# Reordering DVE's reads of the projection banks against its masks, with a larger bank pool, in a hybrid decoder layer

### What does this kernel compute?

```python
h = layer_norm(concatenate([meta, x]), ln_emb_g, ln_emb_b)
z = h @ w_in + b_in                                   # (T, 12800)
xr, gr, q, k, v, ga, mg = split(z)
# branch A: conv, gated linear recurrence, output projection
hr  = rg_lru(causal_depthwise_conv(xr, conv_w, conv_b), w_ra, b_ra, w_ri, b_ri, lam)
y_a = (hr * silu(gr)) @ w_rnn_out
# branch B: rotary q/k, window of 128 with sinks and meta tokens, 32 query heads on 4 key heads
o   = sliding_window_sink_attention(rope(q, pos), rope(k, pos), v, sinks)
y_b = (o * silu(ga)) @ w_attn_out
g   = sigmoid(mg)
out = (g[..., :D] * y_a + g[..., D:] * y_b) @ w_o + b_o
return layer_norm(ALPHA * h + out, ln_g, ln_b)[:, N_META:]
# rope: x1, x2 = halves of a head -> [x1*cos - x2*sin, x2*cos + x1*sin]
```

### Which lines change?

DVE's rotary work on a Q or K chunk is split into three parts: two multiplications for each of the chunk's two banks, placed right behind the group that fills the bank, and the subtraction and the addition at the end. `pump()` comes behind the bank's reading, so in DVE's order the reading of a Q bank or a gate bank stands ahead of the masks that `pump()` adds. Banks are taken by least recent use, from larger pools: five banks for the first groups of pass 0, all eight of them at the start of pass 1, and banks 0, 1, 6 and 7 until the first attention item. The turning of the second pass's embeddings on TensorE (`emb_turn`) moves behind the `y` tile of its step, and the output projection waits for the merged tiles one by one and by half instead of for the last one.

```diff
@@ -70,7 +70,9 @@
         self.last_group = {}
         self.nth = {}
         self.zpool = [0, 1, 2]
-        self.zc = self.sc = self.wc = self.mc = 0
+        self.used = [0] * 8
+        self.clock = 0
+        self.sc = self.wc = 0
         self.in_slot = [None] * RING
         for ps in range(2):
             self.one(ps)
@@ -78,16 +80,23 @@
     def add(self, *step):
         self.steps.append(step)
 
+    def use(self, b):
+        self.clock += 1
+        self.used[b] = self.clock
+
     def z(self, key, tile=None):
-        self.zc += 1
-        self.bank[key] = self.zpool[self.zc % len(self.zpool)]
+        b = min(self.zpool, key=lambda i: self.used[i])
+        self.use(b)
+        self.bank[key] = b
         if tile is not None:
             self.last_group[tile] = key
         self.add("z", key, tile)
 
     def s(self, key):
         self.sc += 1
-        self.bank[key] = 3 + self.sc % 3
+        b = 3 + self.sc % 3
+        self.use(b)
+        self.bank[key] = b
 
     def w(self, tile, wide=False):
         i = self.wc % RING
@@ -106,10 +115,12 @@
         self.number("move", key)
         self.add("move", key)
 
-    def rope(self, *key):
-        self.number("rope", key)
-        self.add("rope", key)
-        self.move(key)
+    def rope(self, key, part):
+        if part == 0:
+            self.number("rope", key)
+        self.add("rope", key, part)
+        if part == 2:
+            self.move(key)
 
     def one(self, ps):
         items = []
@@ -136,8 +147,9 @@
         def q_chunk(kh, p, c):
             for a in range(2):
                 self.z((ps, "q", kh, p, c, a), (ps, "q", kh, p, a))
+                self.rope((ps, "q", kh, p, c), a)
                 pump()
-            self.rope(ps, "q", kh, p, c)
+            self.rope((ps, "q", kh, p, c), 2)
 
         def k_tiles():
             for a in range(2):
@@ -146,14 +158,15 @@
         def k_chunk(c):
             for a in range(2):
                 self.z((ps, "k", c, a), (ps, "k", a))
-                pump()
-            self.rope(ps, "k", c)
+                self.rope((ps, "k", c), a)
+            self.rope((ps, "k", c), 2)
 
         def v_block(b):
             self.z((ps, "v", b), (ps, "v"))
             self.add("v", (ps, "v", b))
 
         def early(kh, n):
+            self.zpool = [0, 1]
             if n < 8:
                 self.add("scores", (ps, kh, n))
             if n > 0:
@@ -191,9 +204,9 @@
             for c in range(2):
                 key = (ps, "ga", j, c)
                 self.z(key, tile)
-                pump()
                 self.number("ga", key)
                 ga_step(key)
+                pump()
 
         def xr_chunks(ft):
             self.add("halo", (ps, ft))
@@ -278,8 +291,6 @@
                     self.add("emb_consts", ps)
                     self.add("x_again", (ps, "e", 0))
                     self.add("x_again", (ps, "e", 1))
-                if 11 <= s <= 18:
-                    self.add("emb_turn", s - 11)
                 if 10 <= s <= 17:
                     self.add("emb", s - 10)
                     if s - 8 < 8:
@@ -288,7 +299,11 @@
             if w0 <= s < w0 + 8:
                 self.add("wo", (ps, (s - w0) // 4, (s - w0) % 4))
 
-        self.zpool = [0, 1, 2]
+        def turn(step):
+            if ps == 0 and 13 <= step <= 20:
+                self.add("emb_turn", step - 13)
+
+        self.zpool = [0, 1, 2, 6, 7] if ps == 0 else [0, 1, 2, 3, 4, 5, 6, 7]
         if ps == 0:
             self.add("start", 0)
             self.add("stats", 0)
@@ -332,6 +347,7 @@
                     q_chunk(0, 0, 0)
                 if bi == 7:
                     k_chunk(1)
+            self.zpool = [0, 1, 2, 3, 4, 5, 6, 7]
             v_block(7)
             v_block(8)
             self.add("consts", 0)
@@ -357,7 +373,7 @@
             self.add("carry", 1)
             self.add("values", 1)
 
-        self.zpool = [0, 1]
+        self.zpool = [0, 1, 6, 7]
         for kh in range(3):
             attention(kh, (16.0, 16.0, 14.0)[kh], (3.0, 0.0, 0.0)[kh])
             q_tiles(kh + 1, 0)
@@ -423,8 +439,10 @@
                         f()
             side(2 * c)
             y_tile(1, c)
+            turn(2 * c)
             side(2 * c + 1)
             y_tile(0, c)
+            turn(2 * c + 1)
 
         self.zpool = [0, 1, 2, 3, 4, 5, 6, 7]
         for cg in range(2, 4):
@@ -700,7 +718,7 @@
                         mm = e.matmul(bank[:, 0:n], lhsT=wt[:, kc, :], rhs=HT[ps][:, kc, cs:cs + n], start=kc == 0, stop=kc == 15)
                     mm.then_inc(pe_z.sem, pe_z.step(key))
                     if kind in ("q", "k"):
-                        freed[b] = [(dve_rope, key[:-1] + (1 + 2 * key[-1],))]
+                        freed[b] = [(dve_rope, key + ("sin",))]
                     else:
                         freed[b] = [{"ga": (dve_silu, key + (1,)), "gr": (dve_gr, key + (2,))}.get(kind, (act_z, key))]
                 elif kind == "y":
@@ -740,9 +758,9 @@
                 else:
                     tb, cg = key[2:]
                     wo = wo01[:, cg] if cg < 2 else wo23[ps][:, cg - 2]
-                    w.wait_ge(dve_y, (ps, "mx", 15, 1))
                     take(b)
                     for kc in range(16):
+                        w.wait_ge(dve_y, (ps, "mx", kc, tb // 4))
                         if kc % 4 == 0:
                             w.wait_ge(wo_in[kc // 4], (ps, cg, kc // 4))
                         mm = e.matmul(bank, lhsT=MX[:, kc, tb * 128:tb * 128 + 128], rhs=wo[:, kc, :], start=kc == 0, stop=kc == 15)
@@ -1056,33 +1074,32 @@
                         e.tensor_tensor(out=VM[r0:r0 + 16, :, :], in0=v4(BK[plan.bank[key]][r0:r0 + 16, 0:256]), in1=v4(bv_bc[r0:r0 + 16]),
                                         op=ALU.add).then_inc(dve_v.sem, dve_v.step(key))
                 elif kind == "rope":
-                    ps, c = key[0], key[-1]
+                    ps, c, part = key[0], key[-1], rest[1]
                     cs, n = (CHUNKS_M if key[1] == "k" else CHUNKS)[ps][c]
                     t = TK if key[1] == "k" else TQ + 4 * key[2] + 2 * key[3]
-                    bA, bB = bin_c[:, t:t + 1], bin_c[:, t + 1:t + 2]
-                    zA, zB = [BK[plan.bank[key + (a,)]][:, 0:n] for a in range(2)]
                     i = plan.nth["rope", key]
-                    d = ab[i % 2]
+                    t1, t2, t3, t4 = [r[:, 0:n] for r in rt]
                     cos, sin = cosT[:, cs:cs + n], sinT[:, cs:cs + n]
-                    t1, t2, t3, t4 = [r[:, 0:n] for r in rt]
...
+                    if part < 2:
+                        z, bias = BK[plan.bank[key + (part,)]][:, 0:n], bin_c[:, t + part:t + part + 1]
+                        if part == 0:
+                            w.wait_ge(c_in["cst"], 0)
+                            w.wait_ge(c_in["cos" + str(ps)], 0)
+                            w.wait_ge(c_in["sin" + str(ps)], 0)
+                            if i >= 1:
+                                w.wait_ge(dve_rope, i - 1)
+                        w.wait_ge(pe_z, key + (part,))
+                        by_cos, by_sin = ((t1, t4), (t3, t2))[part]
+                        e.scalar_tensor_tensor(out=by_cos, in0=z, scalar=bias, in1=cos, op0=ALU.add, op1=ALU.mult).then_inc(dve_rope.sem, dve_rope.step(key + (part, "cos")))
+                        e.scalar_tensor_tensor(out=by_sin, in0=z, scalar=bias, in1=sin, op0=ALU.add, op1=ALU.mult).then_inc(dve_rope.sem, dve_rope.step(key + (part, "sin")))
+                    else:
+                        d = ab[i % 2]
+                        if i >= 2:
+                            w.wait_ge(moved[(i - 2) % MOVES], i - 2)
+                        w.wait_ge(dve_rope, key + (1, "sin"))
+                        e.tensor_tensor(out=d[:, 0, 0:n], in0=t1, in1=t2, op=ALU.subtract).then_inc(dve_rope.sem, dve_rope.step(key + (2, "low")))
+                        e.tensor_tensor(out=d[:, 1, 0:n], in0=t3, in1=t4, op=ALU.add).then_inc(dve_rope.sem, dve_rope.step(key + (5,)))
+                        dve_rope.counts[i] = dve_rope.n
```

### Where does the old version spend its time?

The page is one execution under the profiler, slowest core; times in us unless marked ns, Lnnn a source line. Parts: engine busy times, 40 slices in busy tenths (PEclk is TensorE's granted clock), DMA queues, the critical chain, the costliest instruction groups (busy, mean ns, idle before and its releaser), DMA issues.

```text
span 2389.2 us, 32636 instructions; the slowest of 8 cores (2379.7 to 2389.2 us)
## 1 busy us (share of the span) xinstructions
PE 2279.5 (95%) x11680; PEld 1080.6 (45%) x11680; DVE 1329.1 (56%) x1742; ACT 806.7 (34%) x1170; POOL 171.9 (7%) x317
## 2 busy tenths in 40 slices
PE   4999998999999999999998999989999999999998
PEld 4534444555544444444445444434444444444443
DVE  7565666688855365111685665678886441111167
ACT  3345466666621123110000646566554111000100
POOL 1000000000000000111000000000000000100100
PEclk9999999999999999999999999999999999999999
DMA  8343332344479977766874433334445895654573
GB/s 223 63 83 73 72 70 53 68 77 70 75 176 220 232 165 134 122 111 118 242 201 90 86 70 69 63 62 75 72 79 106 216 233 97 115 90 78 87 222 124
DMA packets 93506, 279.65 MB, mean 117 GB/s; under 512 B 29332, under 2 KB 40340, under 8 KB 80916
## 3 DMA queue, kind: packets, MB, share of 16 engines
q0 software_dynamic: 44928, 160.45, 40.1%
q1 hardware_dynamic: 48132, 116.59, 14.7%
q10 hardware_dynamic: 288, 0.52, 0.1%
HBM read 388.65 MB, written 37.75 MB: 178 GB/s over the span
## 4 chain that ended last, share of the span: by engine, by line
PE 87%; DVE 5%; issue 2%; ACT 2%; DMA 2%; SPq 1%; DVEq 0%; ACTq 0%; POOL 0%; POOLq 0%
PE ps L700 53%; PE ps L717 17%; PE ps L748 9%; PE ps L823 2%; PE ps L804 1%; DMA s_all<-x 1%; PE ps L808 1%; PE ps L729 1%; SPq L1428 1%; PE ps L780 1%; DVE s_all L1198 1%; ACT s_all L887 1%; DVE s_all L1075 1%; PE ps L787 0%; DVE s_all L999 0%
## 5 line engine op out<-in xcount | busy, mean ns | idle before, releaser
L700 PE MATMUL ps<-s_all 128*128 128x512 bf16 (+2 forms) x6560 | 1406.0, 374 | 34.3 <-DVE s_all L1075 31.5
L700 PEld LDWEIGHTS ps<-s_all 128*128 128x128 bf16 x6560 | 640.2, 99 | 764.5 <-issue 80.3
L717 PE MATMUL ps<-s_all 128*128 128x512 bf16 x2048 | 450.9, 381 | 0.0
L1252 DVE SCALAR_TENSOR_TENSOR s_all<-s_all,ps 128x512 f32<-128x512 f32 x128 | 87.5, 686 | 533.5 <-PE ps L717 532.8
L968 ACT ACTIVATE s_all<-ps,s_all 128x512 f32<-128x512 f32 x128 | 87.7, 687 | 712.7 <-PE ps L700 706.6
L717 PEld LDWEIGHTS ps<-s_all 128*128 128x128 bf16 x2048 | 201.0, 98 | 241.9 <-issue 4.0
L748 PE MATMUL ps<-s_all 128*128 128x512 bf16 x1024 | 221.3, 379 | 3.8 <-DVE s_all L1260 3.8
L1348 POOL DMA_DIRECT2D s_all<-w_in x196 | 106.7, 545 | 1486.1 <-PE ps L700 1441.5
L887 ACT ACTIVATE s_all<-ps 128x1024 bf16<-128x1024 f32 x128 | 123.7, 1018 | 191.7 <-PE ps L780 191.6
L748 PEld LDWEIGHTS ps<-s_all 128*128 128x128 bf16 x1024 | 100.0, 98 | 125.1 <-issue 4.8
L1198 DVE SCALAR_TENSOR_TENSOR s_all<-s_all 128x1040 f32<-128x1040 f32 (+1 forms) x96 | 124.1, 1293 | 10.3
(11 more groups left out here) (113 smaller groups left out, 1691.4 us busy)
## 6 DMA issues: line engine op xcount, KB each, us to landing
s_all<-w_in POOLq DMA_DIRECT2D x196, 512.0 KB, 5.1
s_all<-x SPq DMA_DIRECT2D x32, 1024.0 KB, 8.7
s_all<-w_attn_out POOLq DMA_DIRECT2D x32, 512.0 KB, 6.0
s_all<-w_rnn_out POOLq DMA_DIRECT2D x32, 512.0 KB, 6.4
r_s<-s_all SPq DMA_DIRECT2D x16, 1024.0 KB, 6.2
s_all<-w_o POOLq DMA_DIRECT2D x32, 512.0 KB, 9.4
s_all<-r_s SPq DMA_DIRECT2D x16, 1024.0 KB, 6.6
out<-s_all SPq DMA_DIRECT2D x15, 1024.0 KB, 4.3
```

Source lines behind the costliest of these rows:

```text
L700: mm = e.matmul(bank[:, 0:n], lhsT=wt[:, kc, :], rhs=HT[ps][:, kc, cs:cs + n], start=kc == 0, stop=kc == 15)
L717: mm = e.matmul(bank, lhsT=wt[:, kc, :], rhs=src[:, kc, 512 * h:512 * h + 512], start=kc == 0, stop=kc == 15)
L1252: e.scalar_tensor_tensor(out=d, in0=d, scalar=1.0, in1=BK[plan.bank[key]], op0=ALU.add, op1=ALU.mult).then_inc(dve_y.sem, dve_y.step(key))
```

### How fast was the old version?

| | |
|---|---|
| time before, median of 3 runs | 2391.55 us (2389.67 to 2391.88) |
| the profiled execution: its time, and the span of its slowest core | 2390.71 us, 2389.2 us |
| TensorE matmul busy | 2279.5 us, 95% of the span |
| DVE busy | 1329.1 us, 56% |
| ACT busy | 806.7 us, 34% |
| share of TensorE in the chain that ended last | 87% |
| mean granted clock of TensorE, by core | 0.984 to 0.987 |

### Faster or slower?

Faster: a run takes 0.93% less time than it did.

The changed kernel takes 2368.93 us (2367.78 to 2369.39), against 2391.55 us (2389.67 to 2391.88) for the kernel before: a ratio of 0.9907, with a 95% interval of 0.9887 to 0.9926, so 22.6 us faster. The forecast was 2357 us, between 2342 and 2376.

A forecast was written before the change was run, and what follows sets the result against it. TensorE, 95% busy, was taken to bound the kernel. 2391.5 us less 31.5 (banks), 6.8 (embeddings), 3.8 (output projection) and 10 (clock), plus 18 (new mask waits), gave 2357 us, between 2342 and 2376.

The forecast's parts named there:

- the waits for unread banks: TensorE's projection groups waiting for DVE to read their bank: all 31.5 us in 18 waits expected to go.
- the waits for the embeddings (6.8 us) and for the merged tiles (3.8 us): TensorE's waits at the embeddings' turning and in front of the output projection: 6.8 us and 3.8 us removed.
- the clock gives back 10 us: TensorE's matmuls after long stalls run at the lower clock; avoiding about four such stalls adds 10 us of gain.
- four long stalls: TensorE stalls expected to go, each costing another 2.9 us at the lower clock.
- about five places per pass: Attention: masks behind a group's reading delay the weighted values by 1.5 to 2.2 us each, some 18 us in all.
- The strongest way to the other side: Masks late at most attention blocks: about 60 waits of 1.5 us, clock falling, ending near 2400 us; slower: chance 0.03.

### Why was the prediction right in its direction and its range, and short in one term?

The main cause of the measured outcome, 22.6 us faster: the larger bank pools at the pass starts (16.7 us: with the old pools the kernel took 2385.59 us instead of 2368.93 us) and the later turning of the embeddings with the finer waits of the output projection (11.8 us: 2380.74 us without them). The new order, in which DVE reads Q and gate banks ahead of the masks, brought nothing of it: with the old order alone put back, the kernel took 2364.49 us, 4.4 us less. The three add up to 24.0 us where the whole is 22.6 us; each was taken away singly from the changed kernel, and that alone fixes no exact sum.

- **That a bank read right behind its group, with more banks at the pass starts, ends the waits for unread banks: right.** All 31.5 us forecast are gone on the slowest core. Of these, 20.5 us depend on the new order (they came back with the old order) and 11.0 us on the pools (they came back with the old pools).
- **That the waits for the embeddings (6.8 us) and for the merged tiles (3.8 us) go: right, but for 2.6 us** that the output projection then spent waiting for its weights on the slowest core. With both edits undone 6.8 and 3.8 us returned.
- **That the clock gives back 10 us: right in size, and by luck.** The same 11680 matmuls took 11.2 us less on the slowest core (7.2 us from median to median of the cores). The forecast counted four long stalls that no longer come, and put the clock that new stalls would cost at nothing. With the masks put first at 15 places, and so without most of the new waits, the matmuls took 2260.1 us, 8.2 us less again: the waits that went were worth about 19 us of clock, and the new ones held some 8 us of it back. Two errors cancelled.
- **That masks behind a group's reading keep the weighted values waiting at about five places per pass, 18 us in all: the right mechanism, and the term that was mis-sized.** These waits cost 29.6 us more than before (41.5 us in 16 waits against 11.9 us in 3), without their clock. This is nearly the whole distance between the forecast and the result: 29.6 - 18 = 11.6 us, against 2368.93 - 2357 = 11.9 us; the smaller misses (2.0 us of another bank wait that also went, 2.6 us for the weights, about 1 us of clock) nearly cancel. The wait per place was put at 1.5 us behind a gate group and 2.2 us behind a Q group; it measured 1.84 (once 1.94) and 2.43 us. The sum had left out that DVE starts 0.1 to 0.2 us behind the group's end, and the values 0.26 us behind the masks' end. The five places per pass that were counted cost 20.9 us. The other 8.7 us lie in the last attention stage of each pass, which the count left out: three waits per pass there, 20.6 us in all, against 11.9 us before in that same stage. Its longest, 6.4 us, existed before at 5.3 us and grew, as a reading now stands between two convolution steps of DVE and the masks.
- **The strongest way to the other side, masks late at most of the 64 attention blocks:** it did not come. (Its own figures, about 60 waits of 1.5 us against 52 us gained, give some 2430 us and not the 2400 us that it names.) A mask that has a group to itself before the next scores is in time: only 16 of the blocks waited. Where the masks and the next block's scores stand behind the same group, the weighted values follow that group with 0.5 us of scores between, and a reading put ahead of the masks keeps them back until the group has ended. With the masks put first at these places alone, mask waits fell to 11.3 us, no bank wait returned on the slowest core, and the kernel took 2331.63 us, 37.3 us less than the changed kernel. That run also shows that the two kinds of waiting are not a trade: both can be had.

### What carries over to other kernels?

Let a stage's first groups use the banks that only a later stage needs: here that took 16.7 us off two pass starts. DVE kept to the order of its program here (it idled 2.28 us with the masks' inputs ready), so moving an operation that still waits for its producer ahead of one whose inputs are ready makes the second wait with the first. Decide that order place by place, by which consumer comes first: here one rule for all places removed 20.5 us of bank waits and added 29.6 us of mask waits, and the same rule with 15 exceptions kept the first and lost the second. When new waits are counted from a schedule, list every place with its neighbours in the order, the last stage included, and do not extrapolate from the regular ones.

### What did the runs show of the hardware?

A wait need not be long to cost clock, and its length alone does not decide. Four of the 16 waits in front of the weighted values in the changed kernel (core 2); each row is a pair of their 128x512 matmuls:

```profile
187.97 0.41 PE L822 MATMUL ps<-s_all 128*64 128x512 bf16 x2 [1.84 <-DVE s_all L1153]
...
286.68 0.60 PE L822 MATMUL ps<-s_all 128*64 128x512 bf16 x2 [2.43 <-DVE s_all L1153]
...
1341.27 0.47 PE L822 MATMUL ps<-s_all 128*64 128x512 bf16 x2 [1.94 <-DVE s_all L1153]
...
1441.57 0.41 PE L822 MATMUL ps<-s_all 128*64 128x512 bf16 x2 [2.43 <-DVE s_all L1153]
```

The mean granted clock was 0.81 between 283 and 292 us, so TensorE was at the lower level, 1.2 GHz, for part of this stretch. In the 10 us from the end of the wait it was 0.83 in the second and third place, and 1.00 in the first and fourth, though the fourth wait was as long as the second. Over all 16 places it was 0.70 to 0.84 after eight waits (6.39, 5.74, three of 2.43, 2.39, 1.94 and 1.85 us) and 1.00 after the other eight (2.43, 2.39, 1.85 and five of 1.84 us). In the kernel with the masks first it was 1.00 between 160 and 170 us (core 2), where the changed kernel has its first such wait (0.83 between 168 and 178 us). What decides the fall was not tried.
